# Attention: projections of the next head or tile placed between the attention units of the present one

### What does this kernel compute?

```python
# latent attention (layers 0 and 3), 8 heads
q  = rmsnorm(cq)  @ w_q          # a plain part (128) and a rotated part (64) per head
kv = rmsnorm(ckv) @ w_kv         # a key part (128) and a value part (128) per head
o  = softmax(concat(q, rope(q_r)) @ concat(k, rope(k_r)).T * 192**-0.5) @ v
# windowed attention (layer 1), 8 tiles of two heads
q = rope(h @ w_q); k = rope(h @ w_k); v = h @ w_v
o_x = softmax_with_sink([q @ k_ctx.T, mask(q @ k_band.T)] * 64**-0.5) @ [v_ctx, v_band]
o_c = softmax_with_sink([q_c @ k_ctx.T]) @ v_ctx
```

### What does the change do?

- The projections of the next head or tile are issued between the units of the present one. Layer 0: after the first unit the plain query, after the second the key, after the third (context) unit the rotated query or the values of the next pair of heads. Layer 3, with two units a head: query and key after the first, the third one after the second. Layer 1: the query after the unit of query tile 3, the key after that of query tile 5.
- Their PSUM banks are those that the units leave free (`spare`); a unit with 256 keys claims one bank per query piece where it claimed two.
- The eviction of a rotated projection is in two parts: the first product, which frees the PSUM bank, at once; the rest (`rest`) after the scaling of the unit that follows.
- The products of zeros stay ahead of tile 0 alone.
- Weight blocks of the latent layers are fetched in the new order, with more pieces per weight tile.

```diff
+    def latent_tiles(base):
+
+        x = [*range(20)]
+        for o in (20, 40, 60):
+            x += [*range(o + 6, o + 10), *range(o, o + 6), *range(o + 10, o + 20)]
+        return [("list", base, tuple(x[i:i + 8])) for i in range(0, 80, 8)]
...
-    idle_before = {2: 14, ("lat", 0, 0): 12, ("lat", 3, 0): 12, "out": 9, "head": 10,
-                   ("tile", True, 0): 17, ("tile", False, 0): 14, ("tile", False, 1): 7}
-
-    def tile_stages(nk, rhs, src, groups, evac, off=0, tok=0, pumps=1, warm=()):
+    idle_before = {2: 14, ("lat", 0, 0): 12, ("lat", 3, 0): 12, "out": 9, "head": 10, "tile": 17}
...
-                g.banks = [banks.take() for _ in range(tok // 2 if tok else len(groups))]
+                g.banks = [banks.claim(i) for i in at] or [banks.take() for _ in range(tok // 2 if tok else len(groups))]
...
-        tmps.drop(j)
-        stage("rope_split", m, c_ - a_, hi, lo, name, free)
-        tmps.drop(m)
+
+        def rest():
+            stage("rope_add", c_ - a_, cs, j, m, name)
+            tmps.drop(j)
+            stage("rope_split", m, c_ - a_, hi, lo, name, free)
+            tmps.drop(m)
+        later(rest)
...
+        def spare(self):
+
+            if self.n == 0:
+                return ()
+            return 13 - self.ob, 5 - self.nt % 2, 4 + self.nt % 2
+
+        def later(self, f):
+
+            if self.before is None:
+                f()
+            else:
+                self.rests.append(f)
...
-                u["bk"].append((banks.claim(2 * s), banks.claim(2 * s + 1)))
+                u["bk"].append(tuple(banks.claim(2 * s + i) for i in range(1 if u["w"] == 256 else 2)))
...
-            b = self.before
-            self.before = u
+            b, rests = self.before, self.rests or ()
+            self.before, self.rests = u, []
...
+            for f in rests:
+                f()
...
+            i, at = h % 2, att.spare()
+            yield play(tile_stages(4, CQP, tq, gr, into(QN[i], "qn", qn), at=at[2 - len(gr):2]))
+            at = att.spare()
+            at = at if with_ctx else at[0:1] + at[2:3]
+            yield play(tile_stages(2, CKP, tk, SEGS, into((KN[0][:, i, :], KN[1][:, i, :]), "kn", kn), at=at[0:2]))
+
+        def beside_head(h):
+
+            if h < 7:
+                yield from make_qk(h + 1)
+            if h < 6:
+                (make_v if h % 2 else make_qr)(h // 2 + 1)
 
         def attend_head(h):
+            between = beside_head(h)
...
+                    for _ in range(1 if with_ctx else 2 - i):
+                        next(between, None)
...
-        make_qk(0)
+        for _ in make_qk(0):
+            pass
         for h in range(8):
-            if h + 1 < 8:
-                make_qk(h + 1)
-            if h % 2 and h < 6:
-                make_qr(h // 2 + 1)
-                make_v(h // 2 + 1)
             attend_head(h)
...
+                    if qt == 3 and tile < 7:
+                        make_q(tile + 1)
+                    if qt == 5 and tile % 2 == 0 and tile < 6:
+                        make_k(tile // 2 + 1)
...
-            if tile + 1 < 8:
-                make_q(tile + 1)
-            if tile % 2 == 0 and tile < 6:
-                make_k(tile // 2 + 1)
             attend_tile(tile)
...
-                if qt == 2 and s == 0:
-                    warm(bk[0], (None, idle_before["tile", h == 0, h % 2]))
+                if qt == 2 and h == 0 and s == 0:
+                    warm(bk[0], (None, idle_before["tile"]))
...
+        def rope_add(n, cs, j, m, name):
+            rot, tm = TMP[:, j.i, 0:n], TMP[:, m.i, 0:n]
```

More of the change, by code:

```diff
@@ L277, in stage @@
         order.append((kind, args))
-    tiles = [*range(33), 34, 35, 33, *range(36, 172), 172, 173, ("values", 174, 182), ("values", 175, 183),
+    def latent_tiles(base):
[3 more added lines that the diff above has]
+        return [("list", base, tuple(x[i:i + 8])) for i in range(0, 80, 8)]
+    tiles = [*range(33), 34, 35, 33, *range(36, 146), *latent_tiles(146), *range(156, 172), 172, 173, ("values", 174, 182), ("values", 175, 183),
              176, 178, 177, 179, 181, 180, 184, 186, 185, 187, *range(188, 220), *(("blocks", 220, x) for x in (0, 8, 16)), ("long", 0), *(("blocks", 220, x) for x in (28, 40, 56)), ("long", 1),
@@ L284, in build_program @@
         tiles += [("long", 0), ("long", 1)] if x else [("short",)]
-    tiles += range(248, wall.shape[0])
+    tiles += [*range(248, 271), *latent_tiles(271), *range(281, wall.shape[0])]
     wt = {"made": 0, "at": 0, "end": {}, "cap": len(tiles) - 1, "limit": len(tiles) - 1, "gone": 0, "six": 0}
@@ L388, in spread, with tile_stages @@
             at = to
-    idle_before = {2: 14, ("lat", 0, 0): 12, ("lat", 3, 0): 12, "out": 9, "head": 10,
-                   ("tile", True, 0): 17, ("tile", False, 0): 14, ("tile", False, 1): 7}
-    def tile_stages(nk, rhs, src, groups, evac, off=0, tok=0, pumps=1, warm=()):
+    idle_before = {2: 14, ("lat", 0, 0): 12, ("lat", 3, 0): 12, "out": 9, "head": 10, "tile": 17}
+    def tile_stages(nk, rhs, src, groups, evac, off=0, tok=0, pumps=1, warm=(), at=()):
         g = Tile(nk, rhs, src, groups, off, tok)
@@ L532, in v_stages, with rope_stages @@
         return tile_stages(KD, H, tH, None, evac, tok=6, warm=first)
-    def rope_stages(g, i, cs, cs_mark, scale, swap, hi, lo, name, free):
+    def rope_stages(g, i, cs, cs_mark, scale, swap, hi, lo, name, free, later):
         b = g.banks[i]
@@ L1070, in __init__ @@
         def __init__(self, ptr):
-            self.ptr, self.before, self.chunk, self.nt, self.n = ptr, None, None, 0, 0
+            self.ptr, self.before, self.chunk, self.nt, self.n, self.rests = ptr, None, None, 0, 0, None
+        def spare(self):
[7 more added lines that the diff above has]
+                self.rests.append(f)
         def scores(self, u):
@@ L1139, in flush, with stacked @@
             self.multiply()
-    def stacked(g, i, dst, name, free):
+    def stacked(g, i, dst, name, free, later):
         a, b = g.groups[i]
@@ L1148, in stacked, with rest @@
             banks.drop(bank)
-            tmps.drop(j)
-            stage("stack", None, None, TMP[:, m.i, 0:NX], m, dst[:, :, a:b], name, free)
-            tmps.drop(m)
+            def rest():
+                stage("rope_add", NX, CS2, j, m, name)
+                tmps.drop(j)
+                stage("stack", None, None, TMP[:, m.i, 0:NX], m, dst[:, :, a:b], name, free)
+                tmps.drop(m)
+            later(rest)
         else:
@@ L1221, in evac @@
                     banks.drop(g.banks[i])
-            play(tile_stages(2, CKP, tk, None, evac, tok=6))
+            play(tile_stages(2, CKP, tk, None, evac, tok=6, at=att.spare()))
         def make_qr(pair):
@@ L1228, in evac @@
                 for i, (a, b) in enumerate(g.groups):
-                    stacked(g, i, QR[:, q.i, :, :], ("qr" if a == NC_ else "qrc", l, pair), (q, free))
-            play(tile_stages(4, CQP, tq, gr, evac, warm=() if pair else [(None, 9)]))
+                    stacked(g, i, QR[:, q.i, :, :], ("qr" if a == NC_ else "qrc", l, pair), (q, free), att.later)
+            play(tile_stages(4, CQP, tq, gr, evac, warm=() if pair else [(None, 9)], at=att.spare()[2 - len(gr):2]))
         def make_qk(h):
@@ L1241, in into @@
                 return evac
-            i = h % 2
-            play(tile_stages(4, CQP, tq, gr, into(QN[i], "qn", qn)))
-            play(tile_stages(2, CKP, tk, SEGS, into((KN[0][:, i, :], KN[1][:, i, :]), "kn", kn)))
+            i, at = h % 2, att.spare()
[8 more added lines that the diff above has]
+                (make_v if h % 2 else make_qr)(h // 2 + 1)
         def attend_head(h):
+            between = beside_head(h)
             for q0, n, k1 in ((2, 2, T), (0, 1, NC_)):
@@ L1321, in evac @@
                     if a == NC_:
-                        rope_stages(g, i, CS2, (s_cs2, "cs2"), None, SW32, dst[0][:, a:b], dst[1][:, a:b], ("kg", l, n), (p, free))
+                        rope_stages(g, i, CS2, (s_cs2, "cs2"), None, SW32, dst[0][:, a:b], dst[1][:, a:b], ("kg", l, n), (p, free), att.later)
                     else:
@@ L1325, in evac @@
                         banks.drop(g.banks[i])
-            play(tile_stages(KD, H, tH, SEGS, evac))
+            play(tile_stages(KD, H, tH, SEGS, evac, at=att.spare()[0:2]))
         def make_q(n):
@@ L1332, in evac @@
                 for i, (a, b) in enumerate(g.groups):
-                    stacked(g, i, Q2[:, q.i, :, :], ("q2" if a == NC_ else "q2c", l, n), (q, free))
-            play(tile_stages(KD, H, tH, SEGS, evac))
+                    stacked(g, i, Q2[:, q.i, :, :], ("q2" if a == NC_ else "q2c", l, n), (q, free), att.later)
+            play(tile_stages(KD, H, tH, SEGS, evac, at=att.spare()[0:2]))
         def attend_tile(tile):
@@ L1795, in score @@
             l, h = u["l"], u["h"]
-            w.wait_ge(*emptied(bk[0]))
-            w.wait_ge(*emptied(bk[1]))
+            wait_all(w, bk)
             base = bk[0].i * 512
```

(12 more changed lines are left out.)

### What did one profiled run look like?

One profiled execution on the slowest core, in us unless ns is written; L12 is line 12 of the kernel. 1 busy time (PEld: TensorE's weight loads), 2 busy tenths in 40 slices (PEclk: granted clock), 3 DMA queues, 4 the chain that ended last, 5 costly groups with the idle time before them and its releaser, 6 DMA issues.

```text
span 3233.7 us, 36177 instructions
## 1 busy us (share of the span) xinstructions
PE 2957.5 (91%) x14524; PEld 2366.7 (73%) x14524; DVE 1836.2 (57%) x3248; ACT 1187.7 (37%) x2079; POOL 93.8 (3%) x176
## 2 busy tenths in 40 slices
PE   7999889999999999889998888999998877989997
PEld 5767658778887787777796777788875556867776
DVE  5446678877675555444635555474435667445444
ACT  4234242232222434434534444452322110454443
POOL 0000000100000100000100000011000000000000
PEclk9999989999999999999999999999998998999999
DMA  6222115645454321002220000233321210322002
GB/s 229 98 85 85 65 52 208 233 143 177 158 180 152 130 92 40 14 1 98 79 59 14 20 7 1 98 118 108 114 68 55 62 58 17 130 72 65 27 1 91
DMA packets 102880, 283.53 MB, mean 88 GB/s; under 512 B 16758, under 2 KB 34455, under 8 KB 102456
## 3 DMA queue, kind: packets, MB, share of 16 engines
q1 hardware_dynamic: 91448, 243.80, 22.7%
q0 software_dynamic: 9392, 32.48, 2.7%
q10 hardware_dynamic: 1872, 4.93, 0.4%
HBM read 257.05 MB, written 24.12 MB: 87 GB/s over the span
## 4 chain that ended last, share of the span: by engine, by line
PE 80%; DVE 10%; ACT 8%; issue 2%; ACTq 0%; DMA 0%; POOL 0%; SPq 0%; DVEq 0%; POOLq 0%
PE ps L1639 19%; PE ps L1641 19%; PE ps L1640 19%; PE ps L1860 4%; PE ps L1672 3%; PE ps L1918 2%; PE ps L1892 2%; ACT pt L2193 2%; PE ps L1847 2%; PE ps L1934 1%; ACT tmp L2185 1%; PE ps L1772 1%; PE ps L1881 1%; ACT tmp L2019 1%; DVE tmp L2533 1%
## 5 line engine op out<-in xcount | busy, mean ns | idle before, releaser
L1639 PE MATMUL ps<-hh,whi 128*128 128x256 f32 (+1 forms) x2424 | 915.5, 378 | 24.8 <-DVE hl L2369 14.4
L1641 PE MATMUL ps<-hh,wlo 128*128 128x256 f32 (+1 forms) x2424 | 871.5, 360 | 0.0
L1640 PE MATMUL ps<-hl,whi 128*128 128x256 f32 (+1 forms) x2424 | 871.2, 359 | 0.0
L1639 PEld LDWEIGHTS ps<-hh,whi 128*128 128x128 f32 x2424 | 459.7, 190 | 126.8 <-issue 23.5
L1640 PEld LDWEIGHTS ps<-hl,whi 128*128 128x128 f32 x2424 | 460.5, 190 | 91.2 <-issue 20.8
L1641 PEld LDWEIGHTS ps<-hh,wlo 128*128 128x128 f32 x2424 | 458.6, 189 | 71.4
L2378 DVE TENSOR_TENSOR wlo<-raw,whi 128x1024 fp32r<-128x1024 f32 x249 | 304.1, 1222 | 252.6 <-ACT whi L1996 252.2
L1996 ACT ACTIVATE whi<-raw 128x1024 fp32r<-128x1024 f32 x249 | 262.7, 1056 | 322.7 <-PE ps L1641 306.8
L1860 PE MATMUL ps<-pt,v 128*128 128x256 f32 x768 | 209.7, 395 | 17.9 <-ACT pt L2193 17.7
L2193 ACT ACTIVATE pt<-ps 128x512 f32<-128x512 f32 (+1 forms) x200 | 109.1, 578 | 275.5 <-PE ps L1847 274.9
L1860 PEld LDWEIGHTS ps<-pt,v 128*128 128x128 f32 x768 | 134.3, 193 | 46.0 <-ACT pt L2193 34.5
(11 more groups left out here) (357 smaller groups left out, 4665.0 us busy)
## 6 DMA issues: line engine op xcount, KB each, us to landing
raw<-in_wall SPq DMA_DIRECT2D x261, 512.0 KB, 3.9
mb<-in_wmod SPq DMA_DIRECT2D x128, 512.0 KB, 3.6
xb<-xpark SPq DMA_DIRECT2D x24, 384.0 KB, 4.8
xpark<-F POOLq DMA_DIRECT2D x32, 256.0 KB, 2.3
upark<-tmp POOLq DMA_DIRECT2D x18, 384.0 KB, 2.7
u<-upark SPq DMA_DIRECT2D x24, 256.0 KB, 3.0
early<-in_wm SPq DMA_DIRECT2D x8, 512.0 KB, 5.6
early<-in_wmod POOLq DMA_DIRECT2D x8, 512.0 KB, 7.1
```

Source lines behind the costliest of these rows:

```text
L1639: e.matmul(out, L[0], R[0], start=start, stop=False)
L1640: e.matmul(out, L[0], R[1], start=False, stop=False)
L1641: return e.matmul(out, L[1], R[0], start=False, stop=stop)
```

### How fast was the old version?

| | |
|---|---|
| time, median of three runs | 3240.44 us (3236.36 to 3243.72) |
| the profiled execution, its time | 3235.46 us |
| the profiled execution, its span | 3233.7 us |
| TensorE matmul (PE) busy | 2957.5 us, 91% of the span |
| VectorE (DVE) busy | 1836.2 us, 57% |
| ScalarE (ACT) busy | 1187.7 us, 37% |
| TensorE clock granted, mean | 0.97 of full speed |
| chain that ended last, by engine | PE 80%, DVE 10%, ACT 8%, issue 2% |

### What was expected?

TensorE was taken to set the pace in attention, standing still where heads or tiles begin. Gains of 16 (zeros), 15 (windowed waits), 8 (clock), 16 and 10 us (latent layers) make 65, less 10 for evictions: 3185 us, range 3150 to 3225.

### What happened to the run time?

The edit saved 0.91% of the run time.

The changed kernel takes 3211.6 us (median of four runs, 3208.81 to 3218.54) against 3242.08 us (median of four, 3236.36 to 3247.41) for the kernel before on the same chip: a ratio of 0.9909, with a 95% interval of 0.9886 to 0.9933. It is faster, by about 30 us. The profiled executions differ less, 3210.8 against 3233.7 us of span, 22.9 us.

A forecast was written before the change was run, and what follows sets the result against it.

The forecast's parts named there:

- Latent layers: Projections fill waits of the first score matmuls: 16 of 24 us back in the first latent layer, 10 in the last.
- Zeros: Windowed layer: 70 of the 87 products of zeros ahead of first units go, saving about 16 us.
- Waits of the windowed layer: First score matmuls there waited 30.8 us, nearly all for the exponential; half, 15 us, was expected back.
- Evictions in the queues between running units: Evictions now standing between the maximum and exponential of running units cost 10 us, taken off the gain.
- Clock: Windowed layer: the granted clock falls after gaps, losing some 20 us; 8 us of it was expected back.
- Strongest way to slower: Evictions and weight splits delay some 90 units by about a microsecond each, clock low at tile starts: about 3260 us; slower 0.07.

### Why was the prediction right in its direction and wrong in the windowed layer?

The measured outcome is 30 us faster (3242.1 to 3211.6 us), where 55 us were forecast. The main cause is that the next head's projections, placed between the units of the two latent layers (0 and 3), fill the waits at the start of each head; in layer 3 the gain hangs on the eviction in two parts as well. With the change in these two layers alone the kernel took 3197.9 us, 0.9877 of before. The windowed part of the change is a loss: its layer (1) takes 8.3 us more in the profile, 559.1 against 550.8 us.

That the time still fell inside the range (3150 to 3225 us) is in part luck: the latent layers gave 31 us where 26 were forecast, while the windowed layer, which was to give 39 us before 10 were taken off, lost 8.

- *Latent layers: projections fill the waits at a head's start; 16 us in layer 0 and 10 us in layer 3.* Right. The profile gives 16.2 and 15.0 us. In layer 0 the first matmuls of the scores with each head's key waited 25.8 us before and 4.5 us after, and about 7 us of other waits came in their place; in layer 3 the same waits fell from 15.8 to 2.5 us. In layer 3 the mechanism is not the placement alone: with all evictions in one piece it lost 10.8 us again, as copies of transposes then stood behind the query's eviction in the queues of ACT and DVE.
- *Zeros: 70 of the 87 products of zeros go, 16 us.* Right in kind and somewhat small: with them put back into the changed kernel the windowed layer took 20.0 us more, and the whole about 22 us more.
- *Waits of the windowed layer: half of 30.8 us comes back.* This step failed. Over the whole layer the first scores waited 32.6 us before and wait 29.7 us after. The projections stand behind the second unit of a tile and the fourth, and the waits ahead of the first and second unit of the next tile, behind the short context units, stay (3.57 and 1.36 us in one tile). Putting the query's projection one unit earlier removed the second of them but raised others: TensorE stood still for 74.8 us in all, against 74.0.
- *Evictions in the queues between running units: 10 us taken off.* The right mechanism, mis-sized, and the main miss. The transposes' waits grew by 13.1 us and those of the value products by 10.5 us, 23.6 us in all, in the windowed layer alone, which eats up the zeros' gain. The cause of the second is shown: when the last step of a rotated eviction (ACT's copy and the DVE subtraction behind it) was issued one unit later, and nothing else changed, the value products' wait fell from 19.7 to 6.9 us and the kernel took 3187.8 us, 0.9849 of before. The first is held by two things at once, the bank and ACT's queue: exchanging the two banks of a projection took 15.2 us off the transposes' wait and put 9.6 us on that of the value products, and the time stayed.
- *Clock: 8 of 20 us come back.* None did with the change: four stretches of 50 us show a mean granted clock of 0.93 after and 0.94 before. Six of the seven new waits of 2.1 us were followed by a fall of the clock. With those waits gone the clock was at 1.00 throughout the same stretches, and TensorE was busy for 13.4 us less.
- *Strongest way to slower: the evictions delay the chain, 3260 us.* It did happen, but in one layer of three, at 8 us net.

What I had not seen is that a two-part eviction has a second part that also stands in a queue. Its ACT copy waits for two DVE operations, and ACT's queue holds the copies of the next transposes behind it.

The windowed layer's 8.3 us add up: TensorE stands still for 19.0 us more (13.1 and 10.5 us more ahead of transposes and value products, 2.9 and 1.7 us less ahead of scores and zeros) and is busy for 10.7 us less, as 70 products of zeros are gone, though the value products are slower. Not settled: the single bank for 256-key scores and the new order of weights were not tried alone.

### What carries over to other kernels?

In these runs, moving independent matmuls into a wait paid where the wait was, and only if the evictions that came with them didn't stand in another engine's queue ahead of work that TensorE needed next. For each such eviction, look in the timeline at which instruction of the running chain follows it on ACT and DVE; an instruction that has to wait for another engine belongs behind the copies that are ready, even a whole unit later. When a change helps in one layer and not in another, read the stretches by layer before judging the whole: here a loss of 8 us in one layer stood behind a gain of 31 us in two others.

### What did the runs show of the hardware?

Taking seven waits of 2.12 us out of one layer gave back about as much again through the clock. With the last step of the eviction one unit later these seven were gone (the value products waited 12.8 us less), the granted clock went from 0.90 to 0.97 to a steady 1.00 in the same stretches, and TensorE was busy for 13.4 us less with the same products; the value products fell from 427 to 386 ns in the mean. The clock of the changed kernel had also fallen behind two waits of 3.6 us ahead of scores; there these measured 2.2 us, so the seven waits are not the whole of it. Waits of 2.3 us ahead of transposes and of 1 to 2.2 us ahead of scores stayed, and the clock held.
